# Three one-pass products in place of the exact down product of an expert block, and a new order in the block

### Which function is being tuned?

```python
def routed_moe(v, w_router, b_router, w_exp_gate, w_exp_up, w_exp_down):
    ...
    xb = vpad[slot_tok].reshape(n_blocks, MOE_BLOCK, dm)

    def expert_block(args):
        x_blk, e = args
        h = jax.nn.silu(x_blk @ w_exp_gate[e]) * (x_blk @ w_exp_up[e])
        return h @ w_exp_down[e]

    yb = lax.map(expert_block, (xb, block_e)).reshape(n_slots, dm)
    y = jnp.zeros((n_tok + 1, dm), jnp.float32).at[slot_tok].add(yb.astype(jnp.float32) * slot_w[:, None])
    return y[:n_tok].reshape(bsz, seq, dm).astype(v.dtype)
```

### What does the change do?

The down weights and the turned hidden rows are now split too: ScalarE writes the leading parts (`leading_down`, `ht_hi`), VectorE the rest of the hidden rows and of half of the weights, GpSimd the rest of the other half (`rest_of_down`). `down` makes three one-pass products for each of its 4 places. TensorE's order becomes `gate_up(b)`, `rows_T(b+1)`, `down(b-1)`, `hidden_T(b)`; ScalarE takes the rows behind the sigmoid, VectorE the rest of rows behind the hidden product. Outside the experts, four strided stores of adaLN vectors on ScalarE's queue become one transpose, one copy and four row stores on SyncE's, and one reload of attention statistics is made in two parts.

```diff
--- before.py
+++ after.py
@@ -461,6 +461,10 @@
         XT_hi, XT_lo = attn_r[:, 2:4, :], SR_r[:, 0:2, :]
         e_hi, e_lo = ([x[:, 4 * r:4 * r + 4, :].rearrange("p a s -> p (a s)") for r in range(2)] for x in (uT_r, ring_r))
         v_row, v_tile = [ring_[:, 4 + i, :] for i in range(2)], ring_[:, 6, :]
+        mod_rows = spare[0:48, 0:P]
+        d_hi = SR_r[:, 2:4, :].rearrange("p a s -> p (a s)")
+        d_lo = [uhi_r[:, 3, :], uhi_r[:, 7, :]]
+        ht_hi, ht_lo = (uhi_r[:, 4, HALF + i * FF:HALF + (i + 1) * FF] for i in range(2))
         x1_again = [uT_[:, (j + 4) % NT, :] for j in range(NT)]
         SIG, HN = (attn_[:, 6, i * HALF:(i + 1) * HALF].rearrange("p (r s) -> p r s", r=2) for i in range(2))
         HT = nb[:, :].rearrange("p (r s) -> p r s", r=2)
@@ -620,6 +624,8 @@
         WO0, MRG0 = len(LOADS) + 4 * KT, T_DONE[-1]
         HI0, SPLIT0, LO0 = WO0 + KT, WO0 + KT, MRG0 + 2 * KT
 
+        mod_turned, mod_copied = c_ready, act_step
+
         def count(b, per, first):
 
             return per * (b + 1) + first
@@ -629,6 +635,13 @@
 
         def expert_quarter(raw_or_split, quarter):
             return raw_or_split[:, S * quarter:S * (quarter + 1)]
+
+        down_hi, down_split, down_split_pool, ht_rest = piece_hi, u_split, piece_step, merged
+        DH0, DS0, DP0, HR0 = MRG0 + 2 * KT, 2 * KT, 96 + 2 * NT, 4 * KT
+
+        def raw_down(eng, b):
+            slot = bass.ds(eng.value_load(block_slot[0:1, bass.ds(b, 1)], min_val=0, max_val=1), 1)
+            return [down_all[:, slot, half * S:(half + 1) * S].rearrange("p a n -> p (a n)") for half in range(2)]
 
         def raw_quarter(eng, b, quarter):
             slot = bass.ds(eng.value_load(block_slot[0:1, bass.ds(b, 1)], min_val=0, max_val=1), 1)
@@ -838,13 +851,13 @@
 
                     sp.wait_ge(scores_ready, N_IDX + first_map(g + 1) + 2)
                     a_queries(g // 8 + 1, g % 8 // 4)
-                if g == 133:
-                    sp.wait_ge(stats_out, 96)
-                    for i, what in enumerate((1, 2)):
-                        for st in range(2):
-                            sp.dma_start(cst[:, st, what, :].rearrange("p (j h) -> p j h", h=4),
-                                         scratch["cst"][i, st].rearrange("(j p h) -> p j h", p=P, h=4)
-                                         ).then_inc(stats_in, 16)
+                if g in (105, 133):
+                    i = 0 if g == 105 else 1
+                    sp.wait_ge(stats_out, 64 + 32 * i)
+                    for st in range(2):
+                        sp.dma_start(cst[:, st, 1 + i, :].rearrange("p (j h) -> p j h", h=4),
+                                     scratch["cst"][i, st].rearrange("(j p h) -> p j h", p=P, h=4)
+                                     ).then_inc(stats_in, 16)
                 if g == 158:
                     sp.wait_ge(weighed, 12)
                     sp.wait_ge(added_C, 4)
@@ -867,6 +880,9 @@
             gate_weights(3)
             for n in range(4):
                 branch_weights(n)
+            sp.wait_ge(mod_copied, 2)
+            for r, c0 in ((0, 16), (1, 40), (2, 32), (3, 24)):
+                sp.dma_start(scratch["gates"][r].rearrange("(k p) -> k p", p=P), mod_rows[c0:c0 + 8, :]).then_inc(gcols_out, 16)
             sp.wait_ge(gcols_out, 64)
             row_sources = (scratch["gates"][0:1, :], t["ln1_g"], t["ln1_b"], scratch["gates"][1:2, :], t["ln2_g"], t["ln2_b"])
             for r in range(3):
@@ -1176,6 +1192,8 @@
             for i in (2, 3):
                 extra("normD", i)
             stand(pe, 1)
+            pe.wait_ge(mod_ready, 2)
+            turn(pb[0][0:48, 0:P], modT[:, :], ident[:]).then_inc(mod_turned, 1)
 
 
             for n in range(4 * KT):
@@ -1198,6 +1216,8 @@
                     pe.wait_ge(proj_taken, n - 1)
                 if n % KT == 0:
                     pe.wait_ge(o_lo, n // KT + 1)
+                if n == 1:
+                    pe.wait_ge(mod_copied, 2)
                 for k in range(2):
                     whi, wlo = wb_hi[n % 4][:, k, :], wb_lo[n % 4][:, k, :]
                     for hf in range(2):
@@ -1288,18 +1308,12 @@
                     last = nc.tensor.transpose(psT[:, k * P:(k + 1) * P], XG[:, r, k * P:(k + 1) * P], ident[:])
                 last.then_inc(xt_ready, 1)
 
-            def pe_slot(b):
-
-                return bass.ds(pe.value_load(block_slot[0:1, bass.ds(b, 1)], min_val=0, max_val=1), 1)
-
-            def gate_up(b, r, slot_asked):
+            def gate_up(b, r):
                 pe.wait_ge(lo_ready, b + 1 + LO0)
                 pe.wait_ge(w_split, count(b, 2, SPLIT0 - 1))
                 if refill(b):
-                    pe.wait_ge(ht_taken, b - 1)
+                    pe.wait_ge(ht_rest, HR0 + b - 1)
                 for k in range(KT):
-                    if k == 1 and slot_asked is not None:
-                        slot = pe_slot(slot_asked)
                     if k == 4:
                         pe.wait_ge(w_split, count(b, 2, SPLIT0))
                     if k == 6:
@@ -1310,7 +1324,6 @@
                     mm(pb[r][:], hi, wlo, start=False, stop=False)
                     last = mm(pb[r][:], lo, whi, start=False, stop=(k == KT - 1))
                 last.then_inc(gu_ready, 1)
-                return slot if slot_asked is not None else None
 
             def hidden_T(b, r):
                 pe.wait_ge(h_ready, b + 1)
@@ -1318,28 +1331,33 @@
                     last = nc.tensor.transpose(pb[r][:, f * P:(f + 1) * P], HN[:, r, f * P:(f + 1) * P], ident[:])
                 last.then_inc(ht_ready, 1)
 
-            def down(b, r, slot):
-                pe.wait_ge(down_in[r], (b // 2 + 1) * 16 if isinstance(b, int) else b * 8 + (16 - 8 * r))
-                pe.wait_ge(ht_taken, b + 1)
+            def down(b, r):
+                pe.wait_ge(ht_rest, HR0 + b + 1)
+                pe.wait_ge(down_split, DS0 + b + 1)
+                pe.wait_ge(down_split_pool, DP0 + b + 1)
                 if refill(b):
                     pe.wait_ge(yb_ready, b - 1)
                 for c in range(2):
                     for f in range(2):
-                        last = mm(psS[r][:, c * HALF:(c + 1) * HALF], HT[:, r, f * P:(f + 1) * P],
-                                  down_all[:, slot, f * S + c * HALF:f * S + (c + 1) * HALF], start=(f == 0), stop=(f == 1))
+                        o, cols = psS[r][:, c * HALF:(c + 1) * HALF], slice(c * HALF, (c + 1) * HALF)
+                        hi, lo = (x[:, f * P:(f + 1) * P] for x in (ht_hi, ht_lo))
+                        dhi = d_hi[:, f * S:(f + 1) * S][:, cols]
+                        mm(o, hi, dhi, start=(f == 0), stop=False)
+                        mm(o, hi, d_lo[f][:, cols], start=False, stop=False)
+                        last = mm(o, lo, dhi, start=False, stop=(f == 1))
                 last.then_inc(down_ready, 1)
 
             def pe_block(b, r, least):
+                gate_up(b, r)
                 if least < NB - 1:
                     rows_T(b + 1, 1 - r, least + 1)
-                slot_before = gate_up(b, r, b - 1 if least >= 1 else None)
                 if least >= 1:
-                    down(b - 1, 1 - r, slot_before)
+                    down(b - 1, 1 - r)
                 hidden_T(b, r)
 
             rows_T(0, 0, 0)
             blocks(pe, pe_block)
-            down(NB - 1, 0, pe_slot(NB - 1))
+            down(NB - 1, 0)
 
             pe.wait_ge(diag_ready, 1)
             pe.wait_ge(yb_ready, NB)
@@ -1470,6 +1488,8 @@
 
             def stats_to_memory(i):
                 act.wait_ge(probs_ready, 96 + 32 * i)
+                if i:
+                    act.wait_ge(stats_out, 64)
                 for st, stat in enumerate((negm, den)):
                     src = stat[:, 64 + 32 * i:96 + 32 * i]
                     dst = scratch["cst"][i, st]
@@ -1516,11 +1536,6 @@
                         take_piece(n)
                     exps(A0)
                     exps(A0 + 1)
-                if g == 130:
-                    act.wait_ge(mod_ready, 2)
-                    for r, c0 in ((0, 16), (1, 40), (2, 32), (3, 24)):
-                        act.dma_start(scratch["gates"][r].rearrange("(k p) -> p k", p=P), modT[:, c0:c0 + 8],
-                                      allow_slow_non_contiguous=True).then_inc(gcols_out, 16)
                 if g == 175:
                     act.wait_ge(ms_ready, 4)
                     for pr in range(2):
@@ -1533,6 +1548,8 @@
             for n in range(2):
                 act.wait_ge(g_in[n], 16)
             stand(act, 1)
+            act.wait_ge(mod_turned, 2)
+            fn(mod_rows, pb[0][0:48, 0:P], ACT.Copy).then_inc(mod_copied, 1)
 
             def leading_weights(n):
                 act.wait_ge(g_in[n % 4], 16 * (n // 4 + 1))
@@ -1612,6 +1629,12 @@
                 for half in range(2):
                     fn(expert_half(e_hi[r], half), raw_half(act, b, half), ACT.Copy).then_inc(w_hi, 1)
 
+            def leading_down(b, r):
```

(39 more changed lines are left out.)

### Where does the old version spend its time?

One profiled execution on the slowest core, in us unless ns is written; L12 is line 12 of the kernel. 1 busy time (PEld: TensorE's weight loads), 2 busy tenths in 40 slices (PEclk: granted clock), 3 DMA queues, 4 the chain that ended last, 5 costly groups with the idle time before them and its releaser, 6 DMA issues.

```text
span 1995.0 us, 25071 instructions
## 1 busy us (share of the span) xinstructions
PE 1704.9 (85%) x8223; PEld 1321.3 (66%) x8224; DVE 1232.3 (62%) x2112; ACT 692.5 (35%) x1331; POOL 428.6 (21%) x344
## 2 busy tenths in 40 slices
PE   3887598989899877688999999999895399988985
PEld 2566477777787755466788888888773366666652
DVE  6449997989899867726312333332863756566647
ACT  1224333433444445546311121211322245444532
POOL 0000232333333300144000000000242143433422
PEclk9888799999999978899999999999997599999997
DMA  9173466778779473211312121120342478866546
GB/s 321 64 181 76 116 174 182 191 201 222 173 187 220 134 103 87 77 43 43 88 41 74 52 62 53 52 62 14 120 139 74 137 272 286 288 202 225 186 170 233
DMA packets 264843, 280.59 MB, mean 141 GB/s; under 512 B 65448, under 2 KB 216800, under 8 KB 264704
## 3 DMA queue, kind: packets, MB, share of 16 engines
q1 hardware_dynamic: 242384, 224.74, 39.3%
q0 software_dynamic: 10336, 37.55, 6.0%
q10 hardware_dynamic: 12024, 17.02, 3.2%
HBM read 266.27 MB, written 67.77 MB: 167 GB/s over the span
## 4 chain that ended last, share of the span: by engine, by line
PE 56%; DVE 22%; issue 7%; DMA 6%; ACT 5%; SPq 3%; ACTq 1%; POOL 1%; DVEq 0%; POOLq 0%
PE psS L1192 6%; PE psS L1194 6%; PE psS L1193 6%; DVE isel L1898 3%; DVE top L1897 3%; PE pb L986 3%; PE pb L987 2%; PE pb L988 2%; PE psS L1328 2%; DMA oT<-in_w_exp_up 2%; PE psT L1134 2%; DVE isel L1914 2%; DVE ring_r L1840 2%; DVE SR L1939 2%; PE psT L1117 2%
## 5 line engine op out<-in xcount | busy, mean ns | idle before, releaser
L1443 ACT ACTIVATE SR<-SR,negm 128x128 f32<-128x128 f32 (+7 forms) x192 | 108.4, 565 | 277.9 <-DVE negm L1939 275.4
L1192 PE MATMUL psS<-uhi_r,ring_r 128*128 128x512 f32 x512 | 200.3, 391 | 3.6 <-DVE ring_r L2053 3.6
L1193 PE MATMUL psS<-uT_r,ring_r 128*128 128x512 f32 x512 | 200.1, 391 | 0.0
L1194 PE MATMUL psS<-uhi_r,ring_r 128*128 128x512 f32 x512 | 200.1, 391 | 0.0
L986 PE MATMUL pb<-uhi_r,ring_r 128*128 128x512 f32 x384 | 164.2, 428 | 11.4 <-DVE ring_r L1840 11.4
L1897 DVE MAX8 top<-isel 128x8 f32<-128x384 f32 (+5 forms) x192 | 170.9, 890 | 2.5
L1898 DVE MATCH_REPLACE8 isel<-top,isel 128x384 f32<-128x384 f32 (+5 forms) x192 | 168.2, 876 | 0.0
L1563 ACT ACTIVATE SR<-psS 128x1024 f32<-128x1024 f32 x32 | 32.9, 1029 | 350.5 <-PE psS L1194 350.5
L988 PE MATMUL pb<-uhi_r,ring_r 128*128 128x512 f32 x384 | 154.1, 401 | 0.0
L987 PE MATMUL pb<-uT_r,ring_r 128*128 128x512 f32 x384 | 153.8, 400 | 0.0
L1613 ACT ACTIVATE uT_r<-oT 128x2048 fp32r x62 | 115.2, 1906 | 60.1 <-DMA oT<-in_w_exp_up 41.6
(11 more groups left out here) (362 smaller groups left out, 3940.7 us busy)
## 6 DMA issues: line engine op xcount, KB each, us to landing
ring<-in_w_in SPq DMA_DIRECT2D x63, 512.0 KB, 3.8
oT<-in_w_exp_gate SPq DMA_DIRECT2D x31, 1024.0 KB
oT<-in_w_exp_up SPq DMA_DIRECT2D x31, 1024.0 KB
isel<-in_w_exp_down SPq DMA_DIRECT2D x31, 1024.0 KB
block_results<-attn ACTq DMA_DIRECT2D x31, 512.0 KB, 5.5
attn_r<-qk_leading SPq DMA_DIRECT2D x52, 256.0 KB, 5.2
attn_r<-qk_remaining SPq DMA_DIRECT2D x51, 256.0 KB, 5.9
qk_leading<-oT_r SPq DMA_DIRECT2D x48, 256.0 KB, 2.9
```

The lines of the kernel that those rows point to most:

```text
L1192: mm(o, whi, hi, start=(k == 0), stop=False)
L1193: mm(o, whi, lo, start=False, stop=False)
L1194: last = mm(o, wlo, hi, start=False, stop=(k == KT - 1))
L1443: fn(map_buffer(a)[:, 0:n], map_buffer(a)[:, 0:n], ACT.Exp, scale=-1.0, bias=negm[:, col:col + 1], accum_out=den[:, col:col + 1]).then_inc ...
```

### How fast was the old version?

| | before |
|---|---|
| median of the runs | 1988.69 us |
| the profiled execution, its time and its span | 1997.06 us, 1995.0 us |
| TensorE (PE) busy | 1704.9 us, 85% |
| VectorE (DVE) busy | 1232.3 us, 62% |
| ScalarE (ACT) busy | 692.5 us, 35% |
| GpSimd (POOL) busy | 428.6 us, 21% |
| PE busy from 1600 to 1650 us, and its share of transfers | 46.75 of 50 us, DMA 0.88 |
| PE busy from 1850 to 1900 us, and its share of transfers | 49.61 of 50 us, DMA 0.56 |
| granted clock in both | 1.00 |

### Did it help?

Change in run time: +0.47%.

The changed kernel took 1997.66 us, the median of 20 runs (1986.86 to 2003.54), the kernel before 1986.84 us (20 runs, 1979.24 to 1993.74). The ratio is 1.0047, 95% interval 1.0034 to 1.006: slower by about 9 us (the two medians lie 10.8 us apart). The 1988.69 us ahead of the prediction is the median of the first three of the 20 runs of before. The profiled execution has a span of 1998.6 us.

A forecast was written before the change was run, and what follows sets the result against it. The prediction took VectorE's round, held up by GpSimd's rests, to bound the expert blocks. From 1988.69 us, 3 us more in the blocks and 5 us behind the last gave 1996 us, range 1960 to 2016 us.

The forecast's parts named there:

- The parts outside the experts: The two small edits outside the expert blocks: the prediction took their effect on the time as nothing.
- 3 us in the blocks: All expert blocks together: 11.1 us a block against 11.0 us before, taken as 3 us more in all.
- TensorE loses 0.9 us of work a block: Down product on TensorE: eight passes in 3.59 us become twelve one-pass products in 2.7 us.
- The rest on GpSimd comes between VectorE's rests and costs 2.2 us a block: Expert block: GpSimd's new rest makes VectorE's down and gate/up rests, ahead of silu, wait; 2.2 us added.
- 11.1 us a block: Expert block: VectorE's round of about 8.5 us, 2.2 us for GpSimd's rest, 0.4 us for the old collision.
- Behind the last block a chain of copies and rests, an estimate of 5 us: After the last expert block: the down product waits for serial copies and rests, about 5 us.
- The strongest way to the faster side: Expert blocks: GpSimd's rest stays hidden, TensorE sets 9.6 to 10 us a block, kernel near 1956 us; faster by over 0.3%: 0.33.

### Why was the prediction right, and where it was right by accident?

The time came out as forecast: slower, 1997.66 us against 1996 us. The reasons did not all hold, so that the total fits is in part luck. In what follows, the leading part of a tensor is its copy rounded to fp32r, the rest is what the rounding left over, and the rows are the turned input rows of a block. By timed ratios, each to the kernel before, the change has three parts:

- The parts outside the experts, alone: ratio 0.9966, about 7 us less. The prediction took them as nothing; that term was missed.
- The new order in an expert block: with these parts and the new order, but the exact product, the ratio was 1.0020. Against 0.9966 that is 0.54%, about 11 us more. The prediction had no term for it.
- The split product on top: 1.0047 against 1.0020, 0.27% or about 5 us more (1 to 10 us, with the two given intervals added in squares). The prediction had 3 us in the blocks and 5 us behind the last.

The parts depend on each other. With the split product in the old order the ratio was 1.0173: there the split costs some 41 us, since TensorE waits for the gathered rows (31.7 us in 13 times), and the new order brings 25 us back. The new order costs 11 us only where the product is exact.

**The main cause of the slowdown.** The new order costs 11 us, the split 5 us more, and the parts outside give 7 us back. The order's cost is seen in the last eight blocks, where two kernels with the same expert code agree (81.4 and 81.2 us): the new order with the exact product took 84.9 us, 0.45 us a block more. The split took 83.6 us there, 0.16 us a block less than the new order alone, and lost that and more behind the last block, 5.8 us. The down product itself became 0.9 us shorter, but TensorE did not hold the block any more: in about these eight blocks it was busy for 77.7 of 84 us, against 80.2 of 81 us with the parts outside alone. What shows that other engines hold it: with the copies of the down weights on ScalarE and their rest on GpSimd both cut to an eighth from the second block on, the kernel took 1986.93 us (ratio 1.0003), and the blocks took 336.5 us from the first to the last gate/up product, just as with the exact product in the new order (336.5 us); in the last eight blocks it gained 0.24 us a block on that kernel. Most of the 0.9 us a block is work taken off an engine that now waits.

**Point by point.**

- "TensorE loses 0.9 us of work a block": held. The twelve products of the last but one block run from 1922.46 to 1925.2 us, 2.7 us in place of 3.59 us for eight records of the exact product. (By the Trainium skill, "FP8 and Floating Point Precision", section "TensorE Precision Notes", true fp32 takes four passes through the array; the trace agrees nearly, a place of the exact product took two records 0.43 us apart, 0.86 us, and a one-pass product 0.225 us.)
- "The rest on GpSimd comes between VectorE's rests and costs 2.2 us a block": this is the step that failed. The mechanism exists, its time was not on the path. In the full change VectorE's rest of the down weights took 1.22 us in the mean, since ScalarE's first half reaches it a microsecond before GpSimd may start. With GpSimd's part alone cut to an eighth the kernel took 1987.94 us, 8 us less in all, where 2.2 us in each of 31 blocks would be 68 us. Only where ScalarE's copies were cut did VectorE's rest grow to 2.88 us, because GpSimd then started first, and that kernel was no faster than the full change (ratio 1.0058). (By the Trainium skill, "SBUF — State Buffer", section "Who interferes with whom", a VectorE instruction with two SBUF inputs contends with a GpSimd one that reads SBUF, for ports that are an exclusive lock, and one with at most one SBUF input, outside VectorE's 2-port modes, does not. The trace agrees: 3.01 us in place of 1.22 us behind a GpSimd operation, and 0.41 us as always for the one with a PSUM input, and so one SBUF input, that ran inside it.)
- "11.1 us a block": the number is near (11.20 us in the profile; 11.05 before, 10.65 with the parts outside alone, 11.05 with the new order too), with another cause in it. VectorE stands 2.8 us a block for the leading parts of the weights that ScalarE makes. Those copies wait, in ScalarE's order, for the turned hidden rows, the copies of the down weights and the store of the last result. In the new order VectorE makes that result behind the rest of the rows, and so 1.2 us later behind the hidden product. With the exact product ScalarE stood 27.2 us ahead of its weight copies in the old order and 86.6 us in the new; together with its waits ahead of the row copy, which the old order puts first, it is 58.3 us and 91.2 us.
- "Behind the last block a chain of copies and rests, an estimate of 5 us": held. From the last gate/up product to the last result it is 14.6 us against 8.9 us before (8.8 us with the exact product in the new order), 5.8 us more. The timeline of the changed kernel shows the chain:

```profile
1926.27 1.06 ACT L1636 ACTIVATE SR_r<-isel 128x1024 fp32r x1 [0.29 <-issue]
...
1927.23 1.04 ACT L1636 ACTIVATE SR_r<-isel 128x1024 fp32r x1
...
1928.46 2.43 POOL L1809 TENSOR_TENSOR uhi_r<-isel,SR_r 128x1024 fp32r<-128x1024 f32 x1 [6.55 <-ACT SR_r L1636]
1931.15 0.76 PE L1345 MATMUL psS<-SR_r,uhi_r 128*128 128x512 f32 x1 [5.59 <-POOL uhi_r L1809]
1931.71 0.63 PE L1346 MATMUL psS<-uhi_r 128*128 128x512 f32 x1
```

  ScalarE's two copies, GpSimd's rest of 2.43 us, and then a down product whose instructions follow each other at 0.43 us in place of 0.225 us, so 5.3 us in place of 2.7 us: TensorE had stood for 5.59 us, and the granted clock from 1931 to 1936 us was 0.50, the lower of its two levels (1.2 of 2.4 GHz). About 2.6 of the 5.8 us are this.
- The strongest way to the faster side, TensorE setting the block at 9.6 to 10 us, did not come in any kernel. With ScalarE's copies and GpSimd's rest both cut, single blocks of 9.8 to 9.9 us alternated with ones of 10.7 us at the end, and the mean of the last eight was 10.4 us.

**What stays open.** That the new order costs 11 us with the exact product is shown by two kernels that differ in nothing else. Why it does is argued from the traces: ahead of the weight copies ScalarE's order has the store of the result, which ends late, and register reads behind it (in one late round of the kernel with the new order and the exact product the result ends at 1891.69 us and the copy starts at 1893.91 us), but no kernel with the store in another place was run. VectorE's own part of the split was cut in no run. In all kernels the chain of work also passes through loads of the up weights (17.2% of 1640 to 1900 us with the parts outside alone, 8.6% with the new order too, 17.6% in the changed kernel), and no run varied them. The fourth block took 16.2 to 18.2 us in the four kernels with the split and the new order, 13.4 us with the exact product in that order and 12.3 us in the old one; its cause stays open. The interval of the 0.54% is roughly 0.25% to 0.83%, when the two given intervals are added in squares. The expert blocks of single executions scattered by 12 us (336.4 against 324.4 us with the same code), so lengths from profiles alone carry no more than that.

### What carries over to other kernels?

When work is moved from a busy engine to idle ones, ask in which order those engines do it, and what else waits behind it there: here 0.9 us of TensorE a block were bought with ScalarE and VectorE work ahead of the next block's weights, and little came of it. Time an edit's parts one by one even if their sum is near zero: 7 us of gain from two small parts outside the experts were hidden under 16 us of loss. Time them together as well: the same order cost 11 us with one product and saved 25 us with the other. A removed cost that brings nothing shows only that another hold is of nearly the same length, and removing both, as done here, can still leave a third.

### What did the runs show of the hardware that was not expected?

The gather's issue on GpSimd is held by VectorE as well. It took 0.98 us in the mean of 25 with the parts outside alone and 1.67 us in the changed kernel, where it falls into VectorE's rests: 2.47 us at 1860.46 us, where it began inside a 2.29 us rest with two SBUF inputs and ended inside the next one. Of the 28 issues in the blocks of the changed kernel the 11 that began well inside such a rest took 2.2 to 3.0 us, 12 that began with 0.3 us of one left took 1.14 us, and the five others 0.98 us. A copy of one column on the same engine took 2.24 us at 1870.01 us in place of 0.18 us. With the split in the old order issues of 2.4 to 3.1 us stood ahead of a wait of TensorE for the gathered rows, 31.7 us in 13 times.

TensorE's granted clock was 1.00 in all six stretches of 50 us from 1600 to 1900 us with the parts outside alone, and 0.93 in four of the six in the changed kernel, where TensorE was busy 41.8 to 44.6 of 50 us (0.93 is a mean over both levels, 1.2 and 2.4 GHz). The gate/up products have a mean of 421 against 401 ns (the first of each three). So a part of the longer block may be the clock; that it fell because of the waits is argued, not shown. It is not the whole: in the last eight blocks the granted clock was 1.00 in both kernels, and they took 83.6 against 81.2 us.
